# A hybrid attention, mLSTM and mixture-of-experts block: another chunk in the place used once, heads issued in pairs, the first norm on two engines

### What is the reference?

```python
def token_mixer(xn, w_in, ...):
    proj = xn @ w_in                       # 1024 x 5640, split in 11 parts
    y_a = moba_attention(rope(heads(a_q)), rope(heads(a_k)), heads(a_v))
    ...                                    # convolution, silu, gates
    h_m = mlstm_chunkwise(...)
    ...
    p_a = y_a @ w_branch[:A_WIDTH]
    p_m = y_m @ w_branch[A_WIDTH:]
    merged = jax.nn.sigmoid(g_a) * p_a + jax.nn.sigmoid(g_m) * p_m
    return merged @ w_out

def expert_block(args):                    # for each expert, on its tokens
    xb, e = args
    hdn = xb @ w_mlp1[e] + b_mlp1[e]       # 1024 x 2048
    glu = jnp.minimum(hdn[:, :D_FF], SWIGLU_LIMIT)
    lin = jnp.clip(hdn[:, D_FF:], -SWIGLU_LIMIT, SWIGLU_LIMIT)
    act = glu * jax.nn.sigmoid(SWIGLU_ALPHA * glu) * (lin + 1.0)
    return act @ w_mlp2[e] + b_mlp2[e]     # 1024 x 1024

h = x + token_mixer(rmsnorm(x, norm_mix_w), ...)
h = h + moe_ffn(rmsnorm(h, norm_ffn_w), ...)
return rmsnorm(h, norm_final_w)
```

### Which lines change?

Four things change.

- `place_used_once` holds chunk 5 of expert 0 and no longer chunk 2; chunks 0 to 4 lie in places 0 to 4, and the first reload of these waits for chunks 0 to 4 in turn. As the chunk now lies over `sga` and `sgm` to the end of the tile, `sig` moves into the tile of `actv`, and `actT` to `smo`. ScalarE waits for the table of tiles before its loop.
- In `scores` and `attend`, two heads are issued side by side, matmul by matmul.
- The second half of the first sum of squares is done by ScalarE; of the split inputs, `xhi` 0 to 3 are written by VectorE and 4 to 7 by ScalarE.
- The load of `wgate` (32 KB) is issued by SyncE behind the second weight unit, not by ScalarE at the start.

```diff
-        actv = moe[:, 3 * N:4 * N]
-        sig = moe2[:, 0:N]
-        actT = moe2[:, N:2 * N].rearrange("p (j c) -> p j c", j=4)
+        sig = moe[:, 3 * N:4 * N]
+        actv = sig
+        actT = smo[:, 1, :].rearrange("p (j c) -> p j c", j=4)
...
+                if u == 1:
+                    sp.dma_start(wgate[:, :, :], ...).then_inc(s_gate, 16)
...
             load(0, 1, 1)
-            load(0, 3, 2)
+            load(0, 2, 2)
             sp.wait_ge(slots_used, Q_OUT)
-            load(0, 4, 3)
-            load(0, 5, 4)
+            load(0, 3, 3)
+            load(0, 4, 4)
             sp.wait_ge(mg_turned, 2 * TT)
-            load(0, 2, None)
+            load(0, 5, None)
...
-            for place, i in enumerate((0, 1, 3, 4, 5)):
+            for i in range(CHUNKS - 1):
                 wait_freed(after, i)
-                m = PLACES + 1 + place
-                load(m // CHUNKS, m % CHUNKS, place)
+                m = PLACES + 1 + i
+                load(m // CHUNKS, m % CHUNKS, i)
...
+            act.wait_ge(s_x, 16 * TT)
+            nc.scalar.activation(xn[:, 1, :], xs[:, 1, :], ACT.Square, accum_out=st[:, 1:2]).then_inc(sumsq, 1)
             norm_root(0)
             split(0)
             act.wait_ge(cols_ready, 1)
-            for k in (2, 3, 6, 7):
+            for k in range(4, 8):
...
             act.wait_ge(firsts, 1)
+            act.wait_ge(count_step, 9)
...
-            def scores(h):
-                o, r = B[4 + h % 4], (h % 2) * ADH
-                q, k = qkT[r:r + ADH, h // 2, :], qkT[r:r + ADH, 4 + h // 2, :]
-                mm(o[:, 0:P], q[:, 0:P], k[:, 0:P], start=True, stop=True)
-                mm(o[:, P:3 * P], q[:, P:S], k[:, :], start=True, stop=True).then_inc(scored, 1)
+            def scores(pair):
+                for lo, hi in ((0, P), (P, S)):
+                    for h in (pair, pair + 1):
+                        r = (h % 2) * ADH
+                        q, k = qkT[r:r + ADH, h // 2, :], qkT[r:r + ADH, 4 + h // 2, :]
+                        last = mm(B[4 + h % 4][:, lo:lo + hi], q[:, lo:hi], k[:, 0:hi], start=True, stop=True)
+                        if lo:
+                            last.then_inc(scored, 1)
...
-            def attend(h):
-                pe.wait_ge(pT_ready, h + 1)
-                mm(o[:, 0:P], v[:, 0, :], p[:, 0:P], start=True, stop=True)
-                mm(o[:, P:S], v[:, 0, :], p[:, P:2 * P], start=True, stop=False)
-                last = mm(o[:, P:S], v[:, 1, :], p[:, 2 * P:3 * P], start=False, stop=True)
+            def attend(pair):
+                pe.wait_ge(pT_ready, pair + 2)
+                for b, (cut, half) in enumerate(((slice(0, P), 0), (slice(P, S), 0), (slice(P, S), 1))):
+                    for h in (pair, pair + 1):
+                        o = B[4 + pair % 4][(h % 2) * ADH:(h % 2 + 1) * ADH, cut]
+                        last = mm(o, av[:, half, h * ADH:(h + 1) * ADH], pt[:, h % 4, b * P:(b + 1) * P],
+                                  start=(half == 0), stop=(b != 1), skip_group_check=True)
+                last.then_inc(apv, 1)
...
             dve.wait_ge(s_x, 16 * TT)
-            for t in range(TT):
-                v.tensor_tensor_reduce(xn[:, t, :], xs[:, t, :], xs[:, t, :], 1.0, 0.0, ALU.mult, ALU.add,
-                                       st[:, t:t + 1]).then_inc(sumsq, 1)
+            v.tensor_tensor_reduce(xn[:, 0, :], xs[:, 0, :], xs[:, 0, :], 1.0, 0.0, ALU.mult, ALU.add,
+                                   st[:, 0:1]).then_inc(sumsq, 1)
+            dve.wait_ge(sumsq, TT)
```

More of the change, by code:

```diff
@@ L224, in build @@
         moe = xn[:, :, :].rearrange("p t n -> p (t n)")
-        moe2 = sgm[:, :, :].rearrange("p t n -> p (t n)")
         xgT = moe[:, 0:N].rearrange("p (j g s) -> p j g s", j=4, g=2)
@@ L344, in _ @@
                 sp.dma_start(raw(u), src).then_inc(landed[slot_of(u)], 16)
+                if u == 1:
+                    sp.dma_start(wgate[:, :, :], w_in2[:, O_MI:O_MI + 2 * MH].rearrange("(k p) n -> p k n", p=P))\
+                      .then_inc(s_gate, 16)
             for j in range(4):
@@ L436, in _ @@
             act.dma_start(rows[56:60, :], m_head_norm_w[0].rearrange("(a b) -> a b", b=P)).then_inc(s_rows, 16)
-            act.dma_start(wgate[:, :, :], w_in2[:, O_MI:O_MI + 2 * MH].rearrange("(k p) n -> p k n", p=P))\
-               .then_inc(s_gate, 16)
             for g in range(2):
@@ L717, in project @@
                             else:
-                                pe.wait_ge(xh_even, 2 * (u + 1))
-                                pe.wait_ge(xh_odd, 2 * (u + 1))
+                                pe.wait_ge(xh_odd if u else xh_even, 4)
                         for j in range(2):
@@ L801, in _ @@
                     last.then_inc(qkT_turned, 1)
-            def scores(h):
-                o, r = B[4 + h % 4], (h % 2) * ADH
-                if h >= 4:
+            def scores(pair):
+                if pair >= 4:
                     pe.wait_ge(yaT_ready, 2)
                     pe.wait_ge(pT_ready, 4)
-                q, k = qkT[r:r + ADH, h // 2, :], qkT[r:r + ADH, 4 + h // 2, :]
-                mm(o[:, 0:P], q[:, 0:P], k[:, 0:P], start=True, stop=True)
-                mm(o[:, P:3 * P], q[:, P:S], k[:, :], start=True, stop=True).then_inc(scored, 1)
+                for lo, hi in ((0, P), (P, S)):
[5 more added lines that the diff above has]
+                            last.then_inc(scored, 1)
             def turn_probs(h):
@@ L817, in turn_probs @@
                 last.then_inc(p_turned, 1)
-            def attend(h):
-                pe.wait_ge(pT_ready, h + 1)
-                o = B[4 + (h - h % 2) % 4][(h % 2) * ADH:(h % 2 + 1) * ADH, :]
-                v = av[:, :, h * ADH:(h + 1) * ADH]
-                p = pt[:, h % 4, :]
-                mm(o[:, 0:P], v[:, 0, :], p[:, 0:P], start=True, stop=True)
-                mm(o[:, P:S], v[:, 0, :], p[:, P:2 * P], start=True, stop=False)
-                last = mm(o[:, P:S], v[:, 1, :], p[:, 2 * P:3 * P], start=False, stop=True)
-                if h % 2:
-                    last.then_inc(apv, 1)
+            def attend(pair):
[6 more added lines that the diff above has]
+                last.then_inc(apv, 1)
             def first_scores():
                 pe.wait_ge(qkT_ready, 4)
-                for h in range(4):
+                for h in range(0, 4, 2):
                     scores(h)
@@ L841, in later_scores @@
                 pe.wait_ge(ymT_ready, MH)
-                for h in range(4, AH):
+                for h in range(4, AH, 2):
                     scores(h)
@@ L852, in _ @@
             for h in range(0, 4, 2):
-                pe.wait_ge(pT_ready, h + 2)
                 attend(h)
-                attend(h + 1)
             pe.wait_ge(pT_ready, 4)
@@ L1092, in _ @@
             with pe.Fori(0, after_first) as i:
-                item(i, [(places[n], place_landed[n], 16) for n in range(2)] + [(once[:, :, :], once_landed, 16)]
-                     + [(places[n], place_landed[n], 16) for n in range(2, 5)])
+                item(i, [(places[n], place_landed[n], 16) for n in range(CHUNKS - 1)] + [(once[:, :, :], once_landed, 16)])
             with pe.Fori(0, (E - 2) // ROUND) as r:
@@ L1123, in norm @@
                 n = TT * i + t + 1
-                dve.wait_ge(sumsq, n + (TT if i else 0))
+                dve.wait_ge(sumsq, max(n, TT) + (TT if i else 0))
                 v.tensor_scalar(st[:, 2 + t:3 + t], st[:, t:t + 1], 1.0 / D, EPS, ALU.mult, ALU.add).then_inc(meansq, 1)
@@ L1146, in lows @@
                      .then_inc(lo_ready, 1)
+            for k in range(4):
+                dve.wait_ge(xT_turned, k // 2 + 1)
+                src = B[4 + k // 2][:, (k % 2) * S:(k % 2 + 1) * S]
+                v.tensor_scalar(xhi[:, k, :], src, wcol(NORM_MIX + k), None, ALU.mult).then_inc(xh_even, 1)
             for half in range(2):
[L1149 to L1152, removed]
                 for k in range(4 * half, 4 * half + 4):
[L1154 to L1158, removed]
+                    if k == 0:
+                        dve.wait_ge(xh_even, 4)
+                    if k == 4:
+                        dve.wait_ge(xh_odd, 4)
                     src = B[4 + k // 2][:, (k % 2) * S:(k % 2 + 1) * S]
```

### What did one profiled run look like?

One profiled execution on the slowest core, in us unless ns is written; L12 is line 12 of the kernel. 1 busy time (PEld: TensorE's weight loads), 2 busy tenths in 40 slices (PEclk: granted clock), 3 DMA queues, 4 the chain that ended last, 5 costly groups with the idle time before them and its releaser, 6 DMA issues.

```text
span 1132.9 us, 14771 instructions
## 1 busy us (share of the span) xinstructions
PE 1078.4 (95%) x5409; PEld 488.6 (43%) x5410; DVE 368.9 (33%) x785; ACT 241.8 (21%) x337; POOL 3.6 (0%) x12
## 2 busy tenths in 40 slices
PE   9999999999999999998999999999988988888896
PEld 8888888533333333333333333333333333333332
DVE  6977787522222222222112222222221111122223
ACT  4845674211111111111111111111111011111112
POOL 0000000000000000000000000000000000000000
PEclk9999999999999999999999999999999999999999
DMA  9645469999999999999999999999999999999994
GB/s 336 218 158 169 151 193 419 429 401 429 428 425 429 428 428 428 430 428 427 429 430 427 428 429 429 428 428 429 428 427 429 429 428 428 429 429 427 429 428 183
DMA packets 47376, 439.07 MB, mean 388 GB/s; under 512 B 6300, under 2 KB 6488, under 8 KB 22680
## 3 DMA queue, kind: packets, MB, share of 16 engines
q1 hardware_dynamic: 45664, 436.70, 92.6%
q10 hardware_dynamic: 1688, 2.03, 0.6%
HBM read 437.67 MB, written 1.05 MB: 387 GB/s over the span
## 4 chain that ended last, share of the span: by engine, by line
PE 66%; DMA 30%; ACT 2%; DVE 1%; issue 0%; SPq 0%; DVEq 0%; ACTq 0%
PE bank L1061 23%; DMA late_slots<-in_w_mlp_dram 22%; PE bank L1087 16%; PE bank L733 9%; DMA ring<-in_w_mlp_dram 8%; PE bank L982 4%; PE bank L1021 3%; PE bank L727 2%; PE bank L901 2%; PE bank L949 2%; PE bank L1005 2%; ACT xn L647 1%; PE bank L997 1%; PE bank L1048 1%; DMA xs<-in_x_dram 0%
## 5 line engine op out<-in xcount | busy, mean ns | idle before, releaser
L1061 PE MATMUL bank<-ring,xn 128*64 128x512 f32 x1232 | 275.1, 594 | 20.7 <-DMA ring<-in_w_mlp_dram 20.7
L1061 PE MATMUL bank<-late_slots,xn 128*64 128x512 f32 x864 | 193.6, 595 | 16.8 <-DMA late_slots<-in_w_mlp_dram 16.8
L1061 PEld LDWEIGHTS bank<-ring,xn 128*64 128x64 f32 x1232 | 87.1, 136 | 192.3 <-issue 145.0
L1087 PE MATMUL bank<-ring,sgm 128*64 128x512 f32 x640 | 143.1, 596 | 0.0
L1565 DVE TENSOR_SCALAR xn<-bank 128x512 f32<-128x512 f32 x33 | 22.8, 692 | 336.2 <-PE bank L1061 336.2
L1061 PEld LDWEIGHTS bank<-late_slots,xn 128*64 128x64 f32 x864 | 60.3, 137 | 143.7 <-issue 107.2
L655 ACT ACTIVATE sgm<-bank 128x512 f32<-128x512 f32 x33 | 19.8, 599 | 450.3 <-PE bank L1061 450.3
L1585 DVE SCALAR_TENSOR_TENSOR moe_y_lo<-bank,st,moe_y_hi 128x512 fp32r<-128x512 f32 x33 | 24.8, 751 | 237.2 <-ACT moe_y_hi L662 237.2
L1087 PE MATMUL bank<-late_slots,sgm 128*64 128x512 f32 x416 | 92.8, 594 | 0.0
L662 ACT ACTIVATE moe_y_hi<-bank,st 128x512 fp32r<-128x512 f32 x33 | 22.7, 687 | 259.4 <-PE bank L1087 259.4
L1087 PEld LDWEIGHTS bank<-ring,sgm 128*64 128x64 f32 x640 | 43.6, 137 | 79.7 <-issue 76.5
(11 more groups left out here) (269 smaller groups left out, 868.7 us busy)
## 6 DMA issues: line engine op xcount, KB each, us to landing
ring<-in_w_mlp_dram SPq DMA_DIRECT2D x114, 2048.0 KB, 35.5
late_slots<-in_w_mlp_dram SPq DMA_DIRECT2D x77, 2048.0 KB, 37.5
ring<-in_w_in_dram SPq DMA_DIRECT2D x22, 1024.0 KB, 5.1
ring<-in_w_branch_dram SPq DMA_DIRECT2D x4, 1024.0 KB, 5.0
ring<-in_w_out_dram SPq DMA_DIRECT2D x4, 1024.0 KB, 7.4
place_used_once<-in_w_mlp_dram SPq DMA_DIRECT2D x1, 2048.0 KB, 14.0
xs<-in_x_dram SPq DMA_DIRECT2D x2, 512.0 KB, 4.0
out_dram<-xn ACTq DMA_DIRECT2D x2, 512.0 KB, 2.7
```

The lines of the kernel that those rows point to most:

```text
L1061: last = mm(B[4 + u][g * C:(g + 1) * C, :], xgT[:, k % 4, k // 4, :], held[k // 2][0][:, k % 2, u * FF + g * N:u * FF + (g + 1) * N], star ...
L1087: last = mm(B[7][g * C:(g + 1) * C, :], actT[:, j, h * C:(h + 1) * C], held[4 + h][0][:, j // 2, (j % 2) * D + g * N:(j % 2) * D + (g + 1) ...
```

### How fast was the old version?

| | before |
|---|---|
| time, median of 3 (lowest to highest) | 1134.52 us (1134.51 to 1136.04) |
| the profiled execution's own time | 1134.87 us |
| its span | 1132.9 us |
| TensorE matmul busy | 1078.4 us (95%) |
| VectorE, ScalarE busy | 368.9 us (33%), 241.8 us (21%) |
| HBM read | 437.67 MB |
| granted TensorE clock, mean | 0.998 |

### Did it help?

Run time stayed within half a per cent, down by 0.18%.

| | before | after |
|---|---|---|
| median of 18 runs each (lowest to highest) | 1135.59 us (1134.51 to 1136.51) | 1132.65 us (1131.77 to 1135.32) |
| the profiled execution's own time | 1134.87 us | 1132.24 us |
| its span | 1132.9 us | 1130.3 us |

The ratio of the times is 0.9982, with an interval of 0.9975 to 0.9989: 2.0 us less, between 1.2 and 2.8. The two profiled executions lie 2.6 us apart. The medians lie 2.9 us apart.

What follows compares the result with a forecast made beforehand. The prediction took the expert weight stream as the bound from about 160 us on. Its terms, 0.7 (norm) + 1.2 (pairs) + 1.3 (hole) = 3.2 us, gave 1131.3 us, range 1129.4 to 1133.3.

Steps and rivals of the forecast that it cites:

- the pairs: Scores and products with V, two heads side by side: saves 0.3 us in each of four stages, 1.2 us in all.
- the 0.7 us of the shorter norm: First norm: second sum of squares, 1.14 us, runs beside the first; four xhi pieces on VectorE give some back.
- The bound: From about 160 us the expert weight stream bounds the kernel; only an earlier start or fewer holes pay.
- The hole: Stream at 238 to 242 us: reload of place 3 waits for chunk 4, losing 1.7 us; 1.3 us won.
- The start: Before the first product: 0.7 us stays from the norm; moving the wgate load adds at most some tenths.
- Moving the wgate load: Load of wgate, moved from ScalarE's start to SyncE: worth at most some tenths of a us.
- The strongest way to end slower: Interleaved weight loads serialise, xhi pieces delay low parts, TensorE loses 2 us net, hole only moves: 1137 us; slower 0.04.

### Why was the prediction right or wrong?

The main cause of the gain is a stream of expert weights that ends 2.64 us earlier in the profiled execution: its first load is issued 1.30 us earlier, since TensorE's path through the mixer is shorter, and it then takes 1.34 us less, mainly as a hole after the first tile is filled. With the place order changed alone (chunk 5 of the first expert, which is used last, in the place that is never reloaded) the kernel was 1.1 us faster than before (0.1 to 2.2) and the stream took 1.37 us less; with all but the place order it was 1.6 us faster (0.6 to 2.6) and the stream took what it had taken before, within 0.2 us. Over all executions the gain is 2.0 us (1.2 to 2.8) and not 2.6, because the changed kernel loses more in its longer executions. Of the 3.2 us forecast, two steps failed: the pairs were priced at 1.2 us and gave 0.75, and the 0.7 us of the shorter norm was forecast for every execution, while the warm-up products at the start, which the prediction left out, take it back in the longer ones.

- The bound. The prediction took the weight stream as the bound from 160 us on, so that only an earlier start or fewer holes pay. That held: the rate between 500 and 1000 us is 428 GB/s in both kernels, and in the profiles the last chunk lands 2.64 us earlier and the span is 2.6 us shorter.
- The hole. It was said to lose 1.7 us, of which 1.3 would be won. The mechanism held: four reloads instead of three were issued before TensorE reached the chunk used in the second product, and the rate at 238 to 242 us was 434 GB/s in place of 221 and 279. The stream became 1.37 us shorter with the place order alone, and 1.14 shorter when it was added to the rest of the change (945.12 against 946.26 us). That 1.34 stands for the whole change is in part the pairs: the last products with V end after the first load is issued (159.48 against 158.75 us before), so their gain moves only later loads; with the pairs alone the stream took 946.09 us, 0.37 less than before. Nor is this a constant: with 17 warm-up products the hole was filled as well, and the stream took 946.36 us, 0.1 less than before, and the rate was 344 to 385 GB/s from 248 to 254 us. A profile of a longer execution had 945.93. The second hole doesn't account for it alone: with the place order alone it was 352 and 360 GB/s from 248 to 252 us, and the stream took 945.09. What decides this was not settled.
- The pairs. This term was mis-sized: 1.2 us was forecast, as 0.3 us at each of four places; the traces show 0.10 and 0.11 for the scores and 0.27 for each product with V, 0.75 in all. The overlap that heads issued one after the other already had was underrated for the scores. An estimate from the warm-up, whose products of 256 columns take 0.43 us each at the full clock: four heads of 384 columns would take 2.6 us one by one and 1.3 us if two always ran side by side. They took 1.61 us before and 1.51 in pairs, so most of the overlap was there already, and a third of what was left was won. The Trainium skill, page "TensorEngine Tiling (Array Packing)", section "Theoretical Speedup", gives up to twice the speed where one dimension is at most 64. Here, issuing side by side two heads that already overlapped brought only a factor of 1.07 for the scores and 1.18 for the products with V.
- The start. "0.7 us stays", after the second sum of squares moved to ScalarE and some was given back for four pieces of xhi in a row, was 0.56 where the norm sets the start: with this part alone, and with 11 warm-up products, the first product started 6.63 us after the norm began, before the change 7.19. The first product came 0.78 us earlier in the profiled execution of the kernel after, but x was there 0.41 us earlier in it too. Moving the wgate load, priced at some tenths at most, shows no gain of its own: the norm began at 5.36 to 6.53 us in eight profiles with the load moved, at 5.47 to 5.77 in three without. The step behind it failed. The prediction saw only the norm ahead of the first transposes. Before, the 14 warm-up products of TensorE ended at 9.64 us and the norm at 10.74, which hid them; now the norm is done at 9.37 and the warm-up, at 9.48, sets the start. In the two longer executions that were profiled the warm-up took 9.18 and 9.34 us, in the shorter one 8.31, since more of its products took 0.85 us and not 0.43. There the first product starts at 13.16 and 13.22 us, 0.2 us later than before, and the term is lost whole (in one of the two x came late too, and the norm was done at 10.54 us, as late as the warm-up). With 17 warm-up products the kernel was 1.4 us slower, and with 11 its longer executions were 1.0 us shorter. The Trainium skill, page "TensorE: Matmul & The Clock Gate", section "What's actually happening", says that the array starts at its low clock until activity releases it, and that the number of slow products varies from run to run; the durations here agree: the same 14 products took 7.76 to 9.34 us.
- The strongest way to end slower, interleaved weight loads that serialise and a late low part, didn't occur: no stage with pairs grew, the first slice, which needs the low parts, took 11.72 us where it had taken 11.73, and from the first product to the end of the third slice the chain of waits stays on TensorE.

What was left out altogether is the other 1.5 us between shorter and longer executions. The times have it before and after. In all three profiles of longer executions, two of the changed kernel and one with the pairs alone, the clock falls to half for 3.4 us around 42 us, at the end of or within 1 us behind 2.1 us of products and transposes with 4 rows. Cutting this run of small work in two left a clock of 0.997 or more in all of eleven executions, while 7 of 18 had 0.996 or less uncut. No longer execution of the kernel before was profiled; that the same fall makes its upper group is likely, as the distance is the same, but not shown. Nor do the runs show why only some executions have it. So in the longer executions the change gains about 1134.7 against 1136.1, 1.4 us, and in the shorter about 1132.2 against 1134.6, 2.4 us; the ratio averages them. The medians, 2.9 us apart, overstate the gain, as that of before lies close to its upper group and that of after in its lower one.

### What carries over to other kernels?

Before shortening a chain at its start, look at what lies behind it: here warm-up products, hidden by 1.1 us, became the start when the norm got shorter, and their length varies from one execution to the next. Compare such a start from the moment its input landed, since that varies too (the norm began between 5.36 and 6.53 us in the traces here). In a kernel bound by a weight stream, count when each place comes free and put the chunk that is used last where nothing waits to be reloaded. Two small instructions that already overlap have little left to gain from another order: take the stage's measured length against its parts before giving it a price.

### What did the runs show of the hardware?

TensorE's clock fell to half although its records show it busy all the time: the stage before the fall was busy 1.00 of each microsecond, but with products of 4 rows (1.92 us) and transposes of 4 rows (0.2 us). With the pairs alone the next slice ran at half the clock from 41.7 to 45.1 us; in the changed kernel such 3.4 us cost 1.5 and 1.6 us. The fall stands in all three profiles taken of longer executions (the heads in pairs alone, the changed kernel twice), and in none of the eight others; the kernel before has such a longer group too, 18 of 33, but no profile of one was taken. With the small work cut in two, the clock was 0.997 or more in all of eleven executions. "Busy" in a row is thus no proof that the clock will be kept. The other thing is the start: the same 14 products took from 7.76 to 9.34 us in nine traces, as three to seven of them took 0.85 us apiece and the rest 0.43.
